# Turned tokens and fp32 products ahead of a convolution and neighbourhood attention block

**Profiler page.** The page is one execution under the profiler, slowest core; times in us unless marked ns, Lnnn a source line. Parts: engine busy times, 40 slices in busy tenths (PEclk is TensorE's granted clock), DMA queues, the critical chain, the costliest instruction groups (busy, mean ns, idle before and its releaser), DMA issues.

```text
span 636.4 us, 5902 instructions; the slowest of 8 cores (630.1 to 636.4 us)
## 1 busy us (share of the span) xinstructions
PE 469.4 (74%) x1844; PEld 233.1 (37%) x1844; DVE 373.4 (59%) x991; ACT 168.7 (27%) x397; POOL 125.4 (20%) x139
## 2 busy tenths in 40 slices
PE   2468899997997567686777688588767756767655
PEld 0038655654554543242333334234322222222222
DVE  0059899986887865555545655555555553444342
ACT  1168442225413211311311311221221131111112
POOL 2000000000000332323323232323232232222200
PEclk9997999999999978889889898979898898898987
DMA  8994978496969899999999999999999999999980
GB/s 235 340 309 118 313 265 267 145 299 229 343 213 316 289 315 336 339 341 342 326 331 342 342 338 344 330 332 339 341 346 343 328 334 324 334 346 340 342 306 34
DMA packets 30433, 192.46 MB, mean 302 GB/s; under 512 B 3329, under 2 KB 3585, under 8 KB 9793
## 3 DMA queue, kind: packets, MB, share of 16 engines
q0 software_dynamic: 18432, 134.23, 62.2%
q1 hardware_dynamic: 11970, 57.86, 27.8%
HBM read 191.55 MB, written 0.52 MB: 302 GB/s over the span
## 4 chain that ended last, share of the span: by engine, by line
DMA 57%; DVE 17%; PE 15%; issue 6%; ACT 2%; SPq 2%; POOL 0%; DVEq 0%
DMA ada_reg<-in_peer_uv,idx 24%; DMA wide_reg<-in_peer_uv,idx 19%; PE ps L776 9%; DMA macc<-in_peer_uv,idx 7%; DMA wide_reg<-in_w_in_t 5%; DVE conv_reg L1124 5%; DVE macc L1110 4%; PE ps L576 2%; DMA ada_reg<-in_w_ada 2%; DVE wide_reg L1051 2%; DVE wide_reg L1073 1%; PE ps L663 1%; SPq L468 1%; SPq L476 1%; DVE slab_reg L1051 1%
## 5 line engine op out<-in xcount | busy, mean ns | idle before, releaser
L1424 DVE CUSTOM_DVE_ANT_0 wide_reg<-wide_reg,ps 128x1024 f32<-128x1024 f32 x63 | 76.9, 1221 | 95.6 <-DMA wide_reg<-in_peer_uv,idx 95.6
L1027 POOL DMA_INDIRECT ada_reg<-in_peer_uv,idx x52 | 49.0, 943 | 323.1 <-DVE idx L1364 211.5
L1424 DVE CUSTOM_DVE_ANT_0 wide_reg<-ada_reg,ps 128x1024 f32<-128x1024 f32 x52 | 63.5, 1221 | 74.4 <-DMA ada_reg<-in_peer_uv,idx 74.4
L776 PE MATMUL ps<-wide_reg 128*128 128x512 f32 x132 | 66.3, 645 | 27.4 <-ACT wide_reg L972 27.4
L776 PE MATMUL ps<-ada_reg,conv_reg 128*128 128x512 f32 x112 | 64.0, 727 | 27.8 <-ACT conv_reg L972 27.8
L1027 POOL DMA_INDIRECT wide_reg<-in_peer_uv,idx x63 | 59.3, 942 | 113.2 <-PE ps L776 111.9
L776 PE MATMUL ps<-wide_reg,conv_reg 128*128 128x512 f32 x120 | 61.5, 658 | 17.8 <-ACT conv_reg L972 17.8
L776 PE MATMUL ps<-ada_reg,wide_reg 128*128 128x512 f32 x96 | 49.4, 662 | 21.1 <-ACT wide_reg L972 21.1
L576 PE MATMUL ps<-wide_reg 128*128 128x158 bf16 (+2 forms) x480 | 56.8, 281 | 5.8 <-DVE wide_reg L1073 4.2
L776 PEld LDWEIGHTS ps<-wide_reg 128*128 128x128 f32 x132 | 26.7, 210 | 67.8 <-ACT wide_reg L972 37.3
L978 ACT ACTIVATE conv_reg<-conv_reg 128x2 f32<-128x2 f32 x64 | 13.0, 203 | 143.5 <-DVE conv_reg L1424 143.5
(11 more groups left out here) (186 smaller groups left out, 547.1 us busy)
## 6 DMA issues: line engine op xcount, KB each, us to landing
ada_reg<-in_w_ada SPq DMA_DIRECT2D x20, 1024.0 KB, 8.8
wide_reg<-in_w_in_t SPq DMA_DIRECT2D x20, 512.0 KB, 6.8
wide_reg<-in_w_out SPq DMA_DIRECT2D x4, 1024.0 KB, 14.3
qkv_reg<-in_wq_t SPq DMA_DIRECT2D x4, 1024.0 KB, 26.4
slab_reg<-in_xs SPq DMA_DIRECT2D x6, 512.0 KB, 22.4
qkv_reg<-in_w_ada SPq DMA_DIRECT2D x3, 1024.0 KB, 22.0
slab_reg<-in_wq_t SPq DMA_DIRECT2D x3, 1024.0 KB, 16.9
slab_reg<-in_bias SPq DMA_DIRECT2D x5, 288.0 KB, 8.2
```

What stands on the lines that cost most here:

```text
L776: last = nc.tensor.matmul(bank(F_BANKS + h), diag[n % DIAGS], uv_buf[n % PAIR_BUFS][:, D + h * HALF:D + (h + 1) * HALF], start=(n == 0), s ...
L1027: pool.indirect_dma_start(uv_buf[n % PAIR_BUFS], None, io["peer_uv"], bass.IndirectOffsetOnAxis(ap=idx[:, n:n + 1], axis=0)).then_inc(uv_i ...
L1424: nc.vector.tensor_tensor_reduce(prod, uv_buf[n % PAIR_BUFS][:, 0:D], banks(Y_BANKS), 1.0, 0.0, ALU.mult, ALU.add, dots[:, n:n + 1]).then_ ...
```

**Timings so far.**

| what | value |
|---|---|
| time, median of 3 | 638.84 us (638.77 to 657.91) |
| the profiled execution's own time | 638.19 us |
| its span on the slowest core | 636.4 us |
| spans of the cores | 630.1 to 636.4 us |
| PE, DVE, ACT, POOL busy | 469.4, 373.4, 168.7, 125.4 us |
| DMA read | 191.55 MB, 302 GB/s over the span |

**Computes.**

```python
mod_lat = silu(c) @ w_ada + b_ada            # six rows of 1024: shift, scale, gate, twice
h_lat = rms_norm(x_lat, g_pre_mix) * (1.0 + sc1) + sh1
h_ctx = rms_norm(x_ctx, g_pre_mix) * (1.0 + csc1) + csh1
# token mixer
p_lat = h_lat @ w_in                         # value, gate: 512 each; q, k, v: 512 each
a, gate = split(p_lat[..., :1024])
u = conv31(a * sigmoid(gate)) + conv_b       # depthwise, 31 taps
conv_lat = silu(layer_norm(u, cn_g, cn_b))
p = softmax(concat([q @ k_window * scale + bias, q @ k_ctx * scale]))   # 8 heads of 64
na_lat = p @ concat([v_window, v_ctx])
x_lat = x_lat + gt1 * rms_norm(concat([conv_lat, na_lat]) @ w_out, g_post_mix)
h = rms_norm(x_lat, g_pre_ffn) * (1.0 + sc2) + sh2
# PEER: 8 heads, two top-16 of 128 keys, top-16 of the sums, 16 experts of 16384 per head
s = einsum(h @ w_q, sub_keys); idx, g = product_key_top16(s)
f = einsum(g * gelu(einsum(h, u_emb[idx])), v_emb[idx])
x_lat = x_lat + gt2 * rms_norm(f, g_post_ffn)
```

**Patch.**

- The host hands over the tokens turned (`xt`: features on the partitions, two halves of 416 keys), in an order in which the core's own tokens stand first; TensorE no longer turns them. The squares of the first half are made by ScalarE, those of the second by VectorE; products with ones add them up over the features, and the root and reciprocal are whole tiles of 128x416.
- Convolution and q tiles are now fp32 products of raw weights with modulated tokens, without a split; q comes right behind the convolution. k and v keep the three bf16 products. Six raw weight slots serve the fp32 tiles.
- Seven `add_mod` stand between the taps (`MOD_AT_TAP`), one before the attention's pairs, two in each pair, two behind.
- ScalarE divides the probabilities; VectorE only makes the reciprocal.
- The second shift's rows (rows 2 and 3 of `gate_rows`) are copied by ScalarE; five banks serve these rows, three before.
- w_out is loaded ahead of the rows of g and of most of the last modulation blocks.

```diff
-        tiles += [("k", c) for c in range(CA - 1)] + [("v", 0), ("k", CA - 1)]
-        tiles += [("v", i) for i in range(1, KD // 2)] + [("q", c) for c in range(CA)]
+        tiles += [("q", c) for c in range(CA)]
+        PLAIN = len(tiles)
+        tiles += [("k", c) for c in range(CA - 1)] + [("v", c) for c in range(KD // 2 - 1)]
+        tiles += [("k", CA - 1), ("v", KD // 2 - 1)]
...
-        GATE_BANKS = [4, 5, 6]
+        GATE_BANKS = [4, 5, 6, 0, 1]
...
-        LO_AT_TAP = {3: 10, 5: 11, 7: 12, 10: 13, 12: 14, 14: 15, 17: 16, 20: 17, 26: 18}
-        MODS_BEFORE_CENTRED = 2
+        LO_AT_TAP = {1: 15, 3: 16, 5: 17, 6: 18, 9: 19}
+        MOD_AT_TAP = {7: 0, 10: 1, 13: 2, 16: 3, 20: 4, 24: 5, 28: 6}
...
+            for k in range(KD):
+                pe.wait_ge(squared, k + 1)
+                nc.tensor.matmul(bank(TOTAL_BANK)[:, 0:FIRST], ones[:], temp[:, k % TEMPS, 0:FIRST], start=(k == 0),
+                                 stop=(k == KD - 1)).then_inc(total_mm, 1)
...
+            def project_plain(tile_range):
+
+                for i in tile_range:
+                    wait_tile(pe, i)
+                    if last_in_bank(i) is not None:
+                        wait_read(pe, last_in_bank(i))
+                for k in range(KD):
+                    if 0 in tile_range:
+                        pe.wait_ge(modulated, k + 1)
+                    for i in tile_range:
+                        c0, width = pieces[i][2:]
+                        last = nc.tensor.matmul(bank(bank_of[i])[:, 0:width], raw_of(i)[:, k * P:(k + 1) * P],
+                                                x_t[0][:, k, c0:c0 + width], start=(k == 0), stop=(k == KD - 1))
...
+            for k in range(KD):
+                act.wait_ge(x_in[k // 2], 16)
...
+                nc.scalar.activation(temp[:, k % TEMPS, 0:FIRST], x_t[0][:, k, :], ACT.Square).then_inc(squared, 1)
...
             def normalise_tokens(g):
                 v.wait_ge(std_done, g + 1)
-                c.then_wait(v, nc.vector.reciprocal(rstd[:, t0:t1], std[:, t0:t1]))
-                for t in range(t0, t1):
-                    r = KEY_ROWS[t]
-                    nc.vector.tensor_scalar(x_sb[0:r, t, :], x_sb[0:r, t, :], rstd[0:r, t:t + 1], None,
-                                            ALU.mult).then_inc(xn_done, 1)
+                c.then_wait(v, nc.vector.reciprocal(rstd_rows[g], rstd_rows[g]))
+                for k in range(KD):
+                    nc.vector.tensor_tensor(x_t[g][:, k, :], x_t[g][:, k, :], rstd_rows[g], ALU.mult).then_inc(xn_done, 1)
...
+            gated(0)
+            square_later()
+            gated(1)
             for n in range(KD):
                 split(n)
-            split_weights(1)
-            split_weights(2)
+                if n == 2:
+                    gated(2)
+                if n == 5:
+                    gated(3)
             normalise_tokens(1)
+            split_weights(PLAIN)
+            for n in range(KD, KD + 4):
+                split(n)
+            split_weights(PLAIN + 1)
+            split_weights(PLAIN + 2)
+            for n in range(KD + 4, 2 * KD):
+                split(n)
...
+                if tap in MOD_AT_TAP:
+                    add_mod(MOD_AT_TAP[tap])
-            for m in range(MODS_BEFORE_CENTRED):
-                add_mod(m)
-            split_weights(len(tiles) - 1)
...
+            def normalise(u):
+                act.wait_ge(rsum_done, u + 1)
+                nc.scalar.activation(score[u % SCORES], score[u % SCORES], ACT.Copy,
+                                     scale=rsum[:, u:u + 1]).then_inc(prob_done, 1)
...
+            for m in range(2, 4):
+                act.wait_ge(gate_mm, m + 1)
+                nc.scalar.copy(macc[:, 1, (m - 2) * HALF:(m - 1) * HALF],
+                               bank(GATE_BANKS[m % len(GATE_BANKS)])).then_inc(shift_read, 1)
...
-                if g >= 2:
-                    add_mod(EARLY + g - 2)
-            add_mod(EARLY + PAIRS - 1)
+                    for m in range(MOD_IN_PAIR):
+                        add_mod(EARLY + 1 + MOD_IN_PAIR * (g - 1) + m)
+            add_mod(LATE - 1)
```

More of the change, by code:

```diff
@@ L49 @@
 OWN_ROWS = OWN // GRID_W
-OWN0 = GRID_W
 WIN_R = 8
@@ L220, in build @@
         att = conv_reg.take(CA, OWN)
+        rstd_rows = [a.rearrange("p c n -> p (c n)")[:, 0:FIRST] for a in (conv_sq, conv_out)]
         conv_std = sb("conv_std", OWN)
@@ L300, in build @@
         ones_set = sem("ones_set")
-        x_in = [sem(f"x_in{t}") for t in range(TT)]
+        x_in = [sem(f"x_in{i}") for i in range(KD)]
         ada_in = [sem(f"ada_in{i}") for i in range(ADAS)]
@@ L425, in wait_split, with slot_of, wait_tile @@
         def wait_split(engine, i):
-            engine.wait_ge(w_lo, i + 1)
+            engine.wait_ge(w_lo, i - PLAIN + 1)
+        def slot_of(i):
+            return i % (RAWS + RING) if i < PLAIN else (i - PLAIN) % RAWS
+        def wait_tile(engine, i):
+            engine.wait_ge(w_in[slot_of(i)], 16 * sum(slot_of(j) == slot_of(i) for j in range(i + 1)))
         def raw_of(i):
-            raw = w_raw[:, i % RAWS]
+            raw = w_raw[:, slot_of(i)] if slot_of(i) < RAWS else w_more[:, slot_of(i) - RAWS]
             return raw.rearrange("p (k n) -> p k n", k=2) if tiles[i][0] == "v" else raw
@@ L489, in _ @@
                 load_tile(i)
-            for t in range(first, TT):
-                load_tokens(t)
-            for i in range(RAWS, 6):
+            for i in range(4, KD):
+                load_tokens(i)
+            for i in range(RAWS, RAWS + RING):
                 load_tile(i)
@@ L507, in _ @@
-            sp.dma_start(x_own[:], io["xs"][OWN0:OWN0 + OWN, :]).then_inc(own_in, 16)
+            for i in range(RAWS + RING, PLAIN):
+                load_tile(i)
+            load_mod(0)
+            load_mod(1)
+            for i in range(PLAIN, PLAIN + RAWS):
+                load_tile(i)
+            load_mod(2)
+            load_mod(3)
+            for i in range(PLAIN + RAWS, PLAIN + 2 * RAWS):
+                load_tile(i)
+            sp.wait_ge(h_lo, 2 * KD)
+            for h in range(HEADS // 2):
+                sp.dma_start(bias[h], io["bias"][h]).then_inc(bias_in[h], 16)
@@ L508, in _ @@
+            for i in range(PLAIN + 2 * RAWS, len(tiles)):
+                load_tile(i)
+            for h in range(HEADS // 2, HEADS):
+                sp.dma_start(bias[h], io["bias"][h]).then_inc(bias_in[h], 16)
+            sp.dma_start(x_own[:], io["x_own"]).then_inc(own_in, 16)
             sp.dma_start(g_post2[:], io["g_rows"][2]).then_inc(own_in, 16)
-            load_tile(19)
-            for m in range(ADAS, EARLY + ADAS):
+            for m in range(ADAS, ADAS + EARLY):
                 load_mod(m)
@@ L519, in _ @@
-            for m in range(EARLY + ADAS, NADA):
+            load_mod(ADAS + EARLY + 1)
+            sp.dma_start(wq[0], io["wq_t"][0]).then_inc(wq_in[0], 16)
+            for m in range(ADAS + EARLY + 2, NADA):
                 load_mod(m)
-            sp.dma_start(wq[0], io["wq_t"][0]).then_inc(wq_in[0], 16)
             sp.wait_ge(biased, HEADS)
@@ L551, in _, with later_groups, later_total @@
             last.then_inc(rows_turned, 1)
[L554 to L567, removed]
+            def later_groups():
+                pe.wait_ge(later_squared, KD)
+                for r in range(2):
+                    for j in range(4):
+                        last = nc.tensor.matmul(bank(TOTAL_BANK)[32 * j:32 * j + 32, 0:FIRST], ones[:, 0:32],
+                                                later_sq[:, 4 * r + j, :], start=(r == 0), stop=(r == 1))
+                last.then_inc(later_mm, 1)
+            def later_total():
+                pe.wait_ge(later_out, 1)
+                nc.tensor.matmul(bank(TOTAL_BANK)[:, 0:FIRST], mean_w[:], rstd_rows[1], start=True,
+                                 stop=True).then_inc(later_mm, 1)
             def make(n, terms):
@@ L591, in project @@
                              for a, b in PARTS for k in range(KD)])
[L593 to L597, removed]
-                wait_split(pe, i)
[L599 to L606, removed]
+            def project_plain(tile_range):
[10 more added lines that the diff above has]
+                                                x_t[0][:, k, c0:c0 + width], start=(k == 0), stop=(k == KD - 1))
+                        if k == KD - 1:
+                            last.then_inc(piece_mm, 1)
+            project_plain(range(2))
+            for i in range(2, PLAIN):
+                project_plain(range(i, i + 1))
+                if i == COPY_LATER_AT - 1:
+                    later_groups()
+                if i == ROOT_LATER_AT - 1:
+                    later_total()
+            for n in range(PLAIN, PLAIN + 2 * CA):
+                i = tiles.index(pieces[n][:2])
+                wait_split(pe, i)
+                pe.wait_ge(h_lo, (1 if pieces[n][2] == 0 else 2) * KD)
+                project(n, 1, i, KEY_HALF)
             def project_v(t):
```

(33 more changed lines are left out.)

233 lines of the change are left out of this document (131 added, 102 removed).

**Estimate beforehand.** Unchanged expert gathers keep the DMA engines full; before them a chain of waits, mostly along VectorE, sets the first gather. Saving 13 to 14 us moves it from 216.42 to near 202 us: 625 us predicted, range 613 to 637.

**Outcome.** Change in run time: +1.8%.

The changed kernel takes 650.42 us (median of 4, 649.64 to 671.87), the kernel before 638.81 us in the same session. The ratio is 1.0181, with a 95% interval of 1.0158 to 1.0204: slower by 1.8%, where 625 us had been predicted. The profiled execution's slowest core spans 647.8 us.

What follows compares the result with a forecast made beforehand.

Steps and rivals of the forecast that it cites:

- forecast near 202 us: Start of the first expert gather, 216.42 us before: 13 to 14 us saved in sum, so it starts near 202 us.
- The gathers don't change; only their start moves: Expert gathers, from 216 us on: they keep the DMA engines full and stay untouched; only the first gather's moment can move.
- The taps start again near 75 us: Convolution taps on VectorE, from 74.7 us before: no gain up to them, though twelve weight splits of about 1.2 us leave.
- Taps, five splits and seven updates take 55 to 56 us: VectorE ahead of the attention scores: 33 us of taps, 6 us of splits, 16.5 us of updates, 55 to 56 us together.
- TensorE is ready by then, with one fp32 product where three bf16 ones stood: TensorE ahead of the attention scores: with fewer products, it is ready when they could start, at 131 to 133 us.
- The scores start at 131 to 133 us: Attention scores: start at 131 to 133 us, not 145.6, as updates' loads run under the taps and a 9.9 us wait goes.
- The 9.9 us wait for a modulation block: Row updates of the modulation, before the attention scores: their 9.9 us wait for weights goes, as loads run under the taps.
- Behind the first scores everything cancels: After the scores start: two more updates (+4.7 us), normalisation (+1.7), eight divisions (-5.2), two row copies (about -1.3): no change.
- The other side: transfers too late: Strongest slower way: w_out and last modulation loads land late, ScalarE's fp32 work delays tokens; taps 12 us late, 3 us waits: 641 us.

**Why the prediction was wrong.**

The prediction was 625 us, faster by 2.2%, with a range of 613 to 637 us; the kernel takes 650.42 us, 1.8% more than before. The main cause is the order of VectorE's and ScalarE's work inside the four attention pairs. From the first to the last copy of turned probabilities they take 35.6 us, and took 22.8 us before, because six modulation updates of 2.35 us stand between these copies instead of two, and, for a smaller part, because ScalarE makes the divisions between its exponentials. With one update in each pair and the division back on VectorE, the ratio fell from 1.0181 (1.0158 to 1.0204) to 1.0077 (1.0047 to 1.0107), and the first gather from 229.6 to 223.0 us: 6.6 of the 13.2 us. The two hang together: one update in each pair alone gave 1.0128 (1.0090 to 1.0166), and the division put back alone, with two updates left in each pair, 1.0210 (1.0181 to 1.0239), with waits of up to 2.8 us for a modulation block. The other half of the 13.2 us was not undone by any run.

The first gather had been forecast near 202 us and came at 229.6 us. Two steps failed, for about half of the miss each. The attention's scores were to start at 131 to 133 us and started at 145.4 us: the taps came late, and TensorE wasn't ready. And the work behind the scores, put at no change, took 13.4 us longer.

Point by point:

- *The gathers don't change; only their start moves.* Right: 420.0 us from the first gather to the end before, 418.2 us after.
- *The taps start again near 75 us.* This is the first step that failed: they start at 86.87 us. Work was counted, not waits. VectorE's work from 40 to 80 us fell from 34.0 to 21.7 us, as it should without the splits, and yet it was done later. It waited 7.6 us for ScalarE's sigmoid and 4.8 us for TensorE's convolution products, and 5.1 us for ScalarE's cast of the first k weights. The chain of waits runs through TensorE: its fp32 products start at 41.67 us, with a granted clock of 0.50 until 46 us where it had been 1.00; VectorE gates the convolution's last tile at 63.78 us, and only behind that come its reciprocal for the second half of the keys (65.84 us), their normalising (68.62 us), ScalarE's modulations (69.24 us) and the cast (76.73 us). The cast by itself could have come 3.3 us sooner at most: when it was put first, it waited until 73.4 us for the weights to land, and the kernel took 653.9 us. The DMA share was 0.98 and 0.96 from 40 to 60 and 60 to 80 us, and had been 0.63 and 0.84; whether the new order of loads made the weights late, and how the 11.8 us divide among these causes, no run tested.
- *Taps, five splits and seven updates take 55 to 56 us.* Near enough: 56.7 us, from 86.87 us to 143.6 us.
- *TensorE is ready by then, with one fp32 product where three bf16 ones stood.* Wrong. At a granted clock of 1.00 a convolution tile cost TensorE 1.83 us in 24 bf16 instructions before, and costs 2.42 us in 16 fp32 ones now (8 blocks of features, two instructions each). So nothing is saved on such a tile; it costs 0.6 us more. TensorE's timeline of the kernel before, a convolution tile and the last projection products:

```profile
56.48 1.83 PE L576 MATMUL ps<-wide_reg 128*128 128x158 bf16 x24
...
149.64 5.37 PE L576 MATMUL ps<-slab_reg,wide_reg 128*64 128x512 bf16 x24
```

  and of the changed kernel:

```profile
58.48 2.42 PE L652 MATMUL ps<-slab_reg,wide_reg 128*128 128x158 f32 x16
...
152.39 5.37 PE L624 MATMUL ps<-slab_reg,wide_reg 128*64 128x512 bf16 x24
```

  And the k products, which no longer follow the convolution's without a gap, begin at 79.08 us, behind a pause of TensorE of 8.2 us; before they began at 72.41 us, behind one of 1.1 us. From there TensorE runs nearly without a pause (busy 59.8 of the 60 us from 80 to 140 us) until the last projection ends at 157.8 us, 2.8 us later than before (155.0). The first copy of turned probabilities stands 1.75 us behind that end in both kernels (156.76 and 159.51 us). So the pairs' start hangs on TensorE, which the forecast of the scores from VectorE's work alone left out: scores read 13 us sooner would not have brought it forward while TensorE's work lasted that long.
- *The scores start at 131 to 133 us.* They start at 145.43 us, 0.2 us earlier than before: the taps' end at 143.6 us sets them. A saving of 13 to 14 us, the whole of the forecast, was spent here. The 9.9 us wait for a modulation block did go, but it was a piece of DMA in the chain and not idle time: VectorE had stood still for its blocks only 2.9 us, and the products that these scores need had ended on TensorE only at 141.1 us, so that there was little to gain.
- *Behind the first scores everything cancels.* This step missed by the whole of the loss. Two more updates than before were put at 4.7 us and the divisions at -5.2 us, as a balance of VectorE's busy time. But the place counts: four more updates moved in between the first and the last copy, into the one stretch where each engine waits for the next, and VectorE couldn't have its 5.2 us: three of the six reciprocals there waited 5.3 us for exponentials that stood behind a division, and a fourth waited 2.9 us for one that stood behind the convolution's silu and two loads of function tables. Of the 12.7 us in the pairs 2.3 came back between the last copy and the gating of y (12.4 us after, 14.7 before): two updates stood there instead of five, and TensorE's output projection set the end.
- *The other side: transfers too late.* The strongest way to a slower time had been put at 641 us, by 12 us for late taps and 3 us of waits for blocks. The late taps came (11.8 us); the waits for blocks were small, 1.0 us on the profiled core. When 2 MB of loads were moved out of the full queue into the idle time under the taps, these waits were gone on all cores and the ratio stayed at 1.0174 (1.0142 to 1.0205).

What stays open is the rest of 5 to 6 us (0.8%). Part of it is the late front: with one update in each pair and the division on VectorE the first copy still stands 2.6 us later than before, and delaying the taps by a further 3.7 us on the profiled core (2.1 us in the median of the cores) made the kernel 3.5 us slower. In the pairs 27.0 us are left against 22.8. With the division on VectorE and the whole order of before put back behind the taps, and so two updates in the pairs, they take 26.1 us and the ratio is 1.0083 (1.0062 to 1.0104); with one update in each pair, the division on VectorE and the convolution's silu moved behind the second pair's exponentials they take 26.1 us too, and the ratio is 1.0084 (1.0057 to 1.0111). Neither brought anything in the time beyond the 1.0077, and the two were not tried together. What TensorE's lower clock does, from 30 to 46 us and in the pairs, was not separated from the rest. Neither were the copies of the second shift's rows on ScalarE and the five banks tried alone; they act behind the gating of y, where the way to the first gather is 22.2 us in both profiled cores (22.2 to 24.3 us over all cores before, 22.2 us after).

**What to carry to other kernels.**

Engines that hand one tile around, as scores, exponentials, turned probabilities and outputs do here, have little room for filler: thinning out updates of 2.35 us there shortened the pairs by 6.2 us for the three taken out, and half of that came back where they were put. Price a change by the marks between which it stands, not by an engine's sum of busy time, and ask of each piece of work that goes what its engine will wait for in its place. A long DMA piece in the chain of waits isn't a cause by itself; the idle time of the engine that used the block (1.05 us of 19.24 here) says what it cost. Look for the other engine that the next step needs: the first copy stood 1.75 us behind TensorE's last projection in both kernels, whatever VectorE had done by then. Compare instruction times only at the same granted clock: two bf16 tiles took 6.01 us in a stretch at 0.56 and 3.49 us at 1.00. And moving one cast ahead is no gain where its weights haven't landed: an engine in order then holds up everything behind it.

**What the runs showed of the hardware.**

- TensorE's clock fell in two stretches where it had not before. From 160 to 180 us the granted clock was 0.74 after and 1.00 before, between the levels of 1.2 and 2.4 GHz. TensorE's timeline of the changed kernel has the eight score products of a pair at either level:

```profile
150.79 1.67 PE L712 MATMUL ps<-qkv_reg 64*128 64x512 f32 x8
...
163.22 2.87 PE L712 MATMUL ps<-qkv_reg 64*128 64x512 f32 x8
...
175.25 3.14 PE L712 MATMUL ps<-qkv_reg 64*128 64x512 f32 x8
```

  The slower two followed idle times of TensorE of 2.4 and 4.8 us ahead of the products before them; together they took 2.7 us more than at 1.67 us each. That was hidden here: they ended at 166.1 and 178.4 us, while VectorE made updates, and it read these scores only at 171.6 and 182.0 us. The other stretch is the front: from 20 to 40 us TensorE was busy 11.4 us at 0.56 after, and 10.4 us at 1.00 before. The Trainium skill, page "TensorE: Matmul & The Clock Gate", part "The HAM clock gate", says that the array's clock is passed on in full or by half according to how busy TensorE has been; the trace agrees in the two levels and in the fall behind the idle times, while from 20 to 40 us the total of busy time doesn't tell the two kernels' levels apart.

- The convolution's tail cost ScalarE three loads of function tables behind the first exponentials (root, silu, exponential again), where the kernel before had none up to the end of the pairs. ScalarE's timeline of the changed kernel:

```profile
157.79 0.58 ACT L938 COPY qkv_reg<-ps 64x512 f32<-64x512 f32 x1 [4.34 <-PE ps L624]
158.39 1.28 ACT L952 ACT_TABLE_LOAD   x1
159.69 1.65 ACT L952 ACTIVATE conv_reg<-conv_reg,vec_sb 128x128 f32<-128x128 f32 x4
...
161.82 1.28 ACT L971 ACT_TABLE_LOAD   x1
163.11 0.99 ACT L971 ACTIVATE qkv_reg<-qkv_reg,neg_max 128x832 f32<-128x832 f32 x1
```

  From the end of the copy (158.37) to the start of the first silu there are 1.32 us. The Trainium skill, page "ScalarE: Activation LUTs", section "What ACT_TABLE_LOAD costs", states about 1283 ns for the load, which the trace has, and about 1380 ns of drain beside it, which it doesn't show here; the measurement decides.

- A reciprocal over a whole tile is dear on VectorE: 2.75 us for 128x416 elements in fp32, against 0.58 us for a product of two tiles of that size.
